# A two-layer decoder step on one core: the gated unit moved into its projection stage, its bias added on VectorE, and the norms reordered

### What is the reference?

```python
def _chunk_spatial(v, w_s, b_s):
    vp = jnp.pad(v, ...).reshape(n, nch, CHUNK, SG_GROUPS, SG_GROUP_DIM)
    w = w_s * jnp.tril(jnp.ones((CHUNK, CHUNK), w_s.dtype))
    y = jnp.einsum('gij,nkjgc->nkigc', w, vp) + b_s.T[None, None, :, :, None]
    return y.reshape(n, tp, c)[:, :t]

def _chunk_mixer(x, w_in, ln_g, ln_b, w_s, b_s, w_o):
    u, v = jnp.split(jax.nn.gelu(x @ w_in), 2, axis=-1)
    v = _layer_norm(v, ln_g, ln_b)
    return (u * _chunk_spatial(v, w_s, b_s)) @ w_o, v

for l in range(DEPTH):
    ...   # mixer: convolution and attention in layer 0, _chunk_mixer in layer 1
    xp = _layer_norm(DN_ALPHA * xp + mp, ln1_g[l], ln1_b[l])
    xp = _layer_norm(DN_ALPHA * xp + _peer(xp, ...), ln2_g[l], ln2_b[l])
    ...   # the same for the sampled tokens xs
```

### What does the change do?

The gated unit's weights are stored with V's half first, so the stage C_INC makes V in its chunks 0 to 7 and U in 8 to 15. V's means follow each chunk from chunk 2 on, its variance comes after chunk 10, its transposes and the mixing over positions after chunks 12 to 15; four of the eight blocks of the mixing come behind the last chunk. The bias is added by VectorE, which reads the mixed block from PSUM, writes it over V and then multiplies U by it; TensorE's bias products are gone. In all norms the gain is put into VectorE's division (one instruction with two multiplications), ScalarE first writes all rounded halves and then the outputs, and the low half is taken from the normed block and the bias instead of from ScalarE's output. A stage behind a norm begins with `begin`: two chunks together, all products with `xh` first and those with `xl` last. After the expert mixer the mean is taken block by block while VectorE adds the blocks, the sampled tokens' eight columns come last, and the last weight split is put behind the subtraction of the mean.

```diff
+MEANS_AT, SQUARES_AT, TURNS_AT = 2, KB + 2, KB + 4
+def spatial_by(n):
+    return min(KB, max(0, 2 * (n - TURNS_AT)))
...
@@ ScalarE
+            def rescale(n, src, bcol, dst, blocks):
+                if n in LN_OF.values():
+                    for k in blocks:
+                        e.wait_ge(ln_normed, 8 * n + k + 1)
+                        e.activation(xh[:, k, :], src[:, k, :], ACT.Identity, bias=vec[:, bcol + k:bcol + k + 1]).then_inc(x_hi, 1)
+                for k in blocks:
                     e.wait_ge(ln_normed, 8 * n + k + 1)
-                    bias, scale = vec[:, bcol + k:bcol + k + 1], vec[:, gcol + k:gcol + k + 1]
-                    if n in LN_OF.values():
-                        e.activation(xh[:, k, :], src[:, k, :], ACT.Identity, bias=bias, scale=scale).then_inc(x_hi, 1)
-                    e.activation(dst[:, k, :], src[:, k, :], ACT.Identity, bias=bias, scale=scale).then_inc(ln_out, 1)
+                    e.activation(dst[:, k, :], src[:, k, :], ACT.Identity, bias=vec[:, bcol + k:bcol + k + 1]).then_inc(ln_out, 1)
...
+            for n in range(N_INC):
+                e.wait_ge(chunk_done, C_INC + n + 1)
+                out = uv[:, (n + KB) % N_INC, :].rearrange("p (h n) -> p h n", h=2)
+                e.activation(out, pstr[:, n % 2, :, 0:HALF], ACT.Gelu_apprx_tanh).then_inc(chunk_taken, 1)
+                round_next(C_INC + n)
+                if n == SQUARES_AT - 1:
+                    squares(2, v_half, range(0, 2))
+                if n == SQUARES_AT:
+                    squares(2, v_half, range(2, KB))
+                    deviation(2)
...
@@ VectorE
                 for k in range(KB):
-                    e.tensor_tensor(src[:, k, :], src[:, k, :], rstd[:], ALU.mult).then_inc(ln_normed, 1)
-                    if split and k >= 2:
-                        split_x(split, xt, [k - 2])
+                    e.scalar_tensor_tensor(src[:, k, :], src[:, k, :], vec[:, gcol + k:gcol + k + 1], rstd[:],
+                                           ALU.mult, ALU.mult).then_inc(ln_normed, 1)
                 if split:
-                    split_x(split, xt, [KB - 2, KB - 1])
+                    for k in range(KB):
+                        e.wait_ge(ln_normed, 8 * n + k + 1)
+                        e.wait_ge(x_hi, 8 * split + k + 1)
+                        e.scalar_tensor_tensor(xl[:, k, :], src[:, k, :], vec[:, gcol + KB + k:gcol + KB + k + 1],
+                                               xh[:, k, :].bitcast(F32), ALU.add, ALU.subtract).then_inc(x_lo, 1)
...
+            def mix(g):
+                e.wait_ge(sg_done, g + 1)
                 e.tensor_tensor(uv[:, g, SEQ:N], uv[:, g, SEQ:N], sps[:, g, :], ALU.mult).then_inc(mix_ready, 1)
-            for g in range(KB):
-                e.wait_ge(sg_done, g + 1)
-                e.tensor_tensor(uv[:, g, 0:SEQ], uv[:, g, 0:SEQ], aux[:, 2 + g % 2, :], ALU.mult).then_inc(mix_ready, 1)
...
+                biased = uv[:, KB + g, 0:SEQ]
+                own.mark(e.tensor_tensor(biased.rearrange("p (t n) -> p t n", t=QT), aux[:, 2 + g % 2, :].rearrange("p (t n) -> p t n", t=QT),
+                                         spread(bs[:, g, :], 1, (P, QT, P)), ALU.add))
+                own.settle()
+                e.tensor_tensor(uv[:, g, 0:SEQ], uv[:, g, 0:SEQ], biased, ALU.mult).then_inc(mix_ready, 1)
...
@@ TensorE
+            def begin(first, base, split):
+                for r in range(2):
...
+                    for k in range(KB):
+                        if r == 0:
+                            e.wait_ge(x_hi, 8 * split + k + 1)
+                        for w in (whi, wlo):
+                            for h in range(2):
+                                e.matmul(pstr[:, r, h, 0:HALF], w[:, (first + r) % RING, k * P:(k + 1) * P],
+                                         xh[:, k, h * HALF:(h + 1) * HALF], start=k == 0 and w is whi, stop=False)
+                for r in range(2):
+                    for k in range(KB):
+                        if r == 0:
+                            e.wait_ge(x_lo, 8 * split + k + 1)
+                        for h in range(2):
+                            mm = e.matmul(pstr[:, r, h, 0:HALF], whi[:, (first + r) % RING, k * P:(k + 1) * P],
+                                          xl[:, k, h * HALF:(h + 1) * HALF], start=False, stop=k == KB - 1)
+                    mm.then_inc(chunk_done, 1)
...
+                for n, d in enumerate(BANKS):
+                    e.wait_ge(acc_taken, layer * KB + max(n + 1, 2))
+                    e.matmul(aux[:, 0, 0:HALF], c(MEAN), res[:, d, 0:HALF], start=n == 0, stop=n == KB - 1)
+                    e.matmul(aux[:, 1, 0:ND - HALF], c(MEAN), res[:, d, HALF:ND], start=n == 0, stop=False)
...
-                    e.matmul(dst, vnt[:, g % 2, t * P:(t + 1) * P], ws[:, g, :], start=True, stop=False)
-                    mm = e.matmul(dst, c(ONES, P, 1), bs[0:1, g, :], start=False, stop=True)
+                    mm = e.matmul(dst, vnt[:, g % 2, t * P:(t + 1) * P], ws[:, g, :], start=True, stop=True)
                 mm.then_inc(sg_done, 1)
+            for n in range(N_INC):
+                if n == 0:
+                    begin(C_INC, taken(C_INC), 3)
+                elif n > 1:
+                    chunk(C_INC + n, taken(C_INC) + n, n % RING)
+                if MEANS_AT <= n < MEANS_AT + KB:
+                    mm = mean_block(uv[:, KB:2 * KB, :], n - MEANS_AT, aux[:, 0:2])
...
+                if n == SQUARES_AT:
+                    variance(2)
+                if n == TURNS_AT:
+                    turn(0)
+                    turn(1)
+                    e.wait_ge(ws_masked, 1)
+                for g in range(spatial_by(n - 1), spatial_by(n) if n + 1 < N_INC else KB):
+                    spatial(g)
+                    if g + 2 < KB:
+                        turn(g + 2)
```

More of the change, by code:

```diff
@@ L640, in residual @@
                         e.wait_ge(ln_out, 8 * LN_OF[n] + k + 1)
+                        e.wait_ge(x_lo, 8 * n + k + 1)
                     e.tensor_scalar(res[:, k, :], xt[:, k, :], ALPHA, None, ALU.mult).then_inc(res_ready, 1)
@@ L719, in round_x, with squares @@
                     e.activation(xh[:, k, :], src[:, k, :], ACT.Copy).then_inc(x_hi, 1)
-            def norm(n, src, gcol, bcol, dst):
-                for k in range(KB):
+            def squares(n, src, blocks):
+                for k in blocks:
                     e.wait_ge(ln_centred, 8 * n + k + 1)
@@ L727, in norm, with deviation @@
                     e.activation(sq[:, k % 2, :], src[:, k, :], ACT.Square).then_inc(ln_sq, 1)
+            def deviation(n):
                 e.wait_ge(ln_var, 8 * n + 8)
                 e.activation(halves(rstd[:]), aux[:, 2:4, 0:HALF], ACT.Sqrt, bias=vec[:, V_EPS:V_EPS + 1]).then_inc(ln_root, 1)
-                for k in range(KB):
-                    e.wait_ge(ln_normed, 8 * n + k + 1)
-                    bias, scale = vec[:, bcol + k:bcol + k + 1], vec[:, gcol + k:gcol + k + 1]
-                    if n in LN_OF.values():
-                        e.activation(xh[:, k, :], src[:, k, :], ACT.Identity, bias=bias, scale=scale).then_inc(x_hi, 1)
-                    e.activation(dst[:, k, :], src[:, k, :], ACT.Identity, bias=bias, scale=scale).then_inc(ln_out, 1)
+            def rescale(n, src, bcol, dst, blocks):
[3 more added lines that the diff above has]
+                        e.activation(xh[:, k, :], src[:, k, :], ACT.Identity, bias=vec[:, bcol + k:bcol + k + 1]).then_inc(x_hi, 1)
+                for k in blocks:
+                    e.wait_ge(ln_normed, 8 * n + k + 1)
+                    e.activation(dst[:, k, :], src[:, k, :], ACT.Identity, bias=vec[:, bcol + k:bcol + k + 1]).then_inc(ln_out, 1)
+            def norm(n, src, bcol, dst):
+                squares(n, src, range(KB))
+                deviation(n)
+                rescale(n, src, bcol, dst, range(KB))
             e.wait_ge(setup_in, 64)
@@ L814, in _ @@
             round_stage(C_WO0, N_WO)
-            norm(0, res, V_LN, V_LN + 8, xt)
+            norm(0, res, V_LN + 8, xt)
             def peer(layer):
@@ L918, in peer @@
                     round_next(C_MIX[layer] + slot)
-                    if slot == 0:
+                    if slot == 1:
                         e.wait_ge(row_turned, layer + 1)
@@ L941, in _ @@
             peer(0)
[L942 to L950, removed]
-                if g >= 2:
-                    e.wait_ge(mix_ready, KB + g - 1)
-                    round_x(uv, [g - 2])
+            norm(1, res, V_LN + 24, xt)
@@ new lines, in take_turned @@
+            def take_turned(g):
+                e.wait_ge(st_done, g + 1)
+                if g >= 2:
+                    e.wait_ge(sg_done, g - 1)
+                e.activation(vnt[:, g % 2, :], aux[:, g % 2, :], ACT.Copy).then_inc(st_ready, 1)
+            v_half = uv[:, KB:2 * KB, :]
+            for n in range(N_INC):
[8 more added lines that the diff above has]
+                    deviation(2)
```

(147 more changed lines are left out.)

### What did one profiled run look like?

One profiled execution on the slowest core, in us unless ns is written; L12 is line 12 of the kernel. 1 busy time (PEld: TensorE's weight loads), 2 busy tenths in 40 slices (PEclk: granted clock), 3 DMA queues, 4 the chain that ended last, 5 costly groups with the idle time before them and its releaser, 6 DMA issues.

```text
span 3417.7 us, 54652 instructions
## 1 busy us (share of the span) xinstructions
PE 3289.0 (96%) x19630; PEld 3114.2 (91%) x19630; DVE 2468.0 (72%) x5134; ACT 1462.5 (43%) x2581; POOL 894.0 (26%) x690
## 2 busy tenths in 40 slices
PE   8988989999999999999998898999999999999998
PEld 7933489999999999999997788999999999999997
DVE  3243258878888878888884327888888878888887
ACT  3222233356666633333333314336666663333333
POOL 3211110010121344545441001002012234445552
PEclk9988999999999999999998879999999999999999
DMA  4254523466787999999981112247678799999994
GB/s 141 91 164 120 158 71 104 139 213 233 273 285 263 338 377 396 377 374 377 376 299 61 56 38 81 97 160 246 238 253 297 286 347 394 391 372 380 369 385 157
DMA packets 315827, 835.35 MB, mean 244 GB/s; under 512 B 32248, under 2 KB 155256, under 8 KB 311440
## 3 DMA queue, kind: packets, MB, share of 16 engines
q1 hardware_dynamic: 233472, 541.63, 45.0%
q0 software_dynamic: 82192, 291.85, 23.5%
HBM read 726.25 MB, written 107.11 MB: 244 GB/s over the span
## 4 chain that ended last, share of the span: by engine, by line
PE 91%; DVE 3%; ACT 2%; DMA 2%; issue 1%; SPq 0%; POOLq 0%; ACTq 0%; POOL 0%; DVEq 0%
PE pstr L1656 30%; PE aux L1733 16%; PE pstr L1733 16%; PE pstr L1445 15%; PE aux L1691 5%; PE pstr L1567 2%; PE pstr L1587 2%; PE aux L1476 1%; PE aux L1485 1%; DMA wraw<-in_v 1%; PE aux L1646 1%; PE pstr L1540 1%; PE aux L1787 1%; PE aux L1786 1%; DVE rstd L1000 0%
## 5 line engine op out<-in xcount | busy, mean ns | idle before, releaser
L967 DVE TENSOR_TENSOR wlo<-wraw,whi 128x1024 fp32r<-128x1024 f32 x600 | 734.0, 1224 | 596.0 <-ACT whi L699 593.5
L699 ACT ACTIVATE whi<-wraw 128x1024 fp32r<-128x1024 f32 x600 | 632.3, 1055 | 308.1 <-PE pstr L1733 198.9
L1656 PE MATMUL pstr<-xh,whi 128*128 128x392 f32 x2048 | 717.8, 350 | 0.0
L1656 PE MATMUL pstr<-xl,whi 128*128 128x392 f32 x2048 | 696.7, 340 | 0.0
L1656 PE MATMUL pstr<-xh,wlo 128*128 128x392 f32 x2048 | 695.8, 340 | 0.0
L672 POOL DMA_INDIRECT rows<-in_ur,idx x256 | 332.7, 1299 | 1378.5 <-DVE hs L1202 822.8
L672 POOL DMA_INDIRECT rows<-in_v,idx x256 | 427.9, 1672 | 425.0 <-DVE ysum L1215 324.2
L1656 PEld LDWEIGHTS pstr<-xh,whi 128*128 128x128 f32 x2048 | 385.1, 188 | 0.1
L1656 PEld LDWEIGHTS pstr<-xl,whi 128*128 128x128 f32 x2048 | 385.1, 188 | 0.0
L1656 PEld LDWEIGHTS pstr<-xh,wlo 128*128 128x128 f32 x2048 | 384.5, 188 | 0.0
L1733 PE MATMUL aux<-wth,whi 128*128 128x392 f32 x1024 | 349.9, 342 | 8.6 <-DVE wtl L1251 8.5
(11 more groups left out here) (240 smaller groups left out, 5287.0 us busy)
## 6 DMA issues: line engine op xcount, KB each, us to landing
wraw<-in_u SPq DMA_DIRECT2D x256, 512.0 KB, 4.4
wraw<-in_v SPq DMA_DIRECT2D x256, 512.0 KB, 7.6
hidden<-hid SPq DMA_DIRECT2D x256, 196.0 KB, 2.8
gates<-gst SPq DMA_DIRECT2D x28, 1792.0 KB, 8.2
hl<-hidden SPq DMA_DIRECT2D x256, 196.0 KB, 8.2
gc<-gates SPq DMA_DIRECT2D x64, 784.0 KB, 12.2
wraw<-in_w SPq DMA_DIRECT2D x88, 512.0 KB, 3.5
kv<-in_ck SPq DMA_DIRECT2D x32, 256.0 KB, 3.1
```

The costliest lines, as they stand in the source:

```text
L699: e.activation(whi[:, s % RING, :], wraw[:, s % RING, :], ACT.Copy).then_inc(w_hi, 1)
L967: e.tensor_tensor(wlo[:, s % RING, :], wraw[:, s % RING, :], whi[:, s % RING, :].bitcast(F32), ALU.subtract).then_inc(w_lo, 1)
L1656: mm = e.matmul(pstr[:, r % 2, 0, 0:ND], w[:, r, k * P:(k + 1) * P], x[:, k, 0:ND], start=k == 0 and w is whi and x is xh, stop=k == KB - ...
```

### How fast was the old version?

| what | value |
|---|---|
| median of three runs | 3419.72 us |
| profiled execution, its own time | 3419.5 us |
| its span | 3417.7 us |
| TensorE matmul busy | 3289.0 us (96%) |
| VectorE busy | 2468.0 us (72%) |
| ScalarE busy | 1462.5 us (43%) |
| chain that ended last: TensorE | 91% |
| mean granted TensorE clock | 0.973 of full speed |

### What was predicted before the run?

The prediction took TensorE to bound the kernel, leaving only the seams and their clock to gain. Gains of 40 us (gated unit), 15, 5 and 3 summed to 63 us, giving 3357 us, range 3338 to 3378.

### Did it help?

The edit saved 2.2% of the run time.

The changed kernel took 3340.31 us (median of four runs, 3337.26 to 3350.37), the kernel before 3418.97 us (also of four): a ratio of 0.9776 with a 95% interval of 0.9752 to 0.9799, or 79 us less. The forecast was 3357 us, 3338 to 3378: the direction and the range held, and the gain was larger than the 63 us to which the forecast adds up. The time lies 2 us above the lower end of the range.

What follows compares the result with a forecast made beforehand.

Steps and rivals of the forecast that it cites:

- The step that failed: Gated unit: work moved between the chunks of U should keep a clock near 1.00, instead of much of it at 0.50.
- the unit's part: Seam between the gated unit's projection and the output stage: of 76 us some 36 stay, 40 us gained.
- The bias products: Gated unit's mixing: four bias products of 0.72 us per block go away from its 5.6 us of mixing.
- The tail: Gated unit, behind the last chunk: four blocks mixed, rounded and split there, estimated to cost 10 us.
- the variance with its wait: Gated unit: variance with TensorE waiting for ScalarE's squares, estimated to cost 9 us.
- two more mean blocks: Gated unit: two mean blocks, estimated to cost 2 us.
- The mixing: Gated unit: a block's remaining 3.7 us at half clock becomes about 1.9 at full clock, 15 us for eight blocks.
- The three starts behind a norm: Stages behind norms: with high products first, two chunks done about 5 us sooner; three stages begin so, 15 us gained.
- The mean and the weight split behind the expert mixer of layer 0: Layer 0, behind the expert mixer: mean overlaps the additions and the weight split leaves the chain, 5 us gained.
- The end: End of the kernel, behind the expert mixer: 3 us gained.
- The forecast's first step: Whole kernel: TensorE never waits inside the stages, so only the seams between stages, and their clock, can be gained.
- The forecast's rival: Last six chunks: TensorE waits, clock falls to 0.50; 36 us plus 30 us of waits, 3423 us; chance of slower 0.02.

### Why the forecast had the side and the range right, but not the main cause

**The cause of the gain.** The largest part came from taking the one-row bias products off TensorE. With the unit inside its stage, putting them back cost 33 us (3372.8 against 3340.3 us); with the unit behind its stage, taking them off gave 36 us (3395.4 to 3359.0 us). Moving the unit into the stage is worth 19 us with the bias on VectorE and 23 us with the products. The norms give 22 us (3417.1 to 3395.4 us). 36, 19 and 22 make 77 us of the 79 measured. Between two fixed points of the traces, the end of the second projection chunk and the end of the third output chunk, the bias products cost 34 us inside the stage (162.0 against 128.1 us) and 38 behind it (179.6 against 141.4), and the place 13 us with the bias on VectorE (141.4 against 128.1) and 18 with the products: the ranking is the same, but the worth of the place is known only as 13 to 23 us. Most of the 33 to 36 us is the form of the product: with 128 rows instead of one, the same 32 products gave back 25 us inside the stage and, as the only edit to the kernel before, 29 us (3417.3 to 3388.0 us). The small rest between the 128-row products and VectorE's addition, 8 us by the medians and 4 us between those two points, is not clear of the intervals (0.9790 and 0.9776, each good to about 0.002).

**The step that failed.** The forecast said that the work, once between the chunks, would run at a clock near 1.00 because of its place. The place alone does not do that. With the one-row products put back between the chunks the granted clock fell to 0.50 there, with TensorE waiting for nothing, and one chunk of 48 products took 7.98 us instead of 5.74. With the products gone but the mixing left behind its stage, the granted clock went from a mean of 0.66 in one window of 15 us to 1.00 in the next. With 128-row products in the old place the mixing began at half clock after the idle norm and was at full clock 3 us later. So the clock fell over the idle norm, and the one-row products kept it low.

**What was luck.** The clock did stay at 1.00 in the changed kernel, but because the same change took the one-row products away; with the norms and the move alone, and the products kept, the gain was 44 us (3417.1 to 3372.8 us), not 63. The forecast had the products as a part of the price, not as what held the clock down. That the time lies inside the range, 2 us from its lower end, says little for the sum: the unit's part was 14 us too small.

**The bias products were under-priced.** The forecast took them off at 0.72 us each, 23 us in all at half clock, and halved the rest for the clock. That term was too small, since the mixing products paid for their neighbours as well: 0.72 us beside a one-row product, 0.43 us beside a 128-row one at the same half clock, 0.22 us at full clock. A block forecast at 1.9 us took 1.33 (0.89 of mixing and 0.44 of transposes).

**The sum for the unit.** Forecast: 36 of 76 us stay, 40 gained; measured between fixed points of the two traces: 53.7 us gained. The tail was forecast at 10 us and took 11, the variance with its wait 9 and took 8 (1886.6 to 1894.6 us), two more mean blocks 2 and took 1.8. The mixing was forecast at 15 and took 6.2 us inside the stage: besides the price of a block, four of the eight blocks were counted twice, there and in the tail. And the output stage starts at full clock: 126 products took 15.4 us, so the 144 of its first three chunks would take 17.6 us at that rate, where they took 19.7 in the kernel before.

**The norms.** Forecast 23 us, measured 22, but the terms differ. The three starts behind a norm, with two chunks together and the high products first, were put at 15 us; by the traces they are worth 13, and making the two chunks one after the other again costs those same 13 us in the trace (19 us by the medians, 3359.6 against 3340.3 us; the other 6 have no place in the trace). The mean and the weight split behind the expert mixer of layer 0 were put at 5 us and brought 9: the mean ended 8.5 us after the last expert product instead of 17.9 us. The end was put at 3 us and brought 1, since there the mean before ran at full clock (7.26 us instead of 9.78) and no weight split stood ahead of it. The forecast's first step, that TensorE never waits inside the stages, is too wide: it holds for the projections and the output, but in the attention of the kernel before TensorE waits 16.4 us for VectorE and 12.3 us for ScalarE. The changed kernel has the same waits there.

**The way it could have been slower.** The forecast's rival, TensorE waiting between the last chunks and the clock falling to 0.50 there, did not occur: the clock stayed at 1.00 and the waits for VectorE's mixing were 2.6 us. Between the chunks the clock fell in one kernel only, the one with the one-row products there, and it fell without a wait.

### What carries over to other kernels?

A row of "busy" TensorE says neither how fast it runs nor that its weight loads overlap: read the time of one product beside the clock, and ask why a small product takes as long as it does. A bias added as a product of one row between full products was dear here, 33 to 36 us for 32 of them; where the bias can lie in all partitions, the identity gave the same sum for 0.22 us each, or another engine adds it when it reads the result, as VectorE did here. When a change moves work and takes some away as well, undo each by itself, since here the part that looked like a detail was the larger.

### What did the runs show of the hardware that was not expected?

Around each one-row product the weight load stopped running ahead. Loads of the kernel with the one-row products inside the stage, at full clock, and loads of the changed kernel, which has 128-row products alone (start us, us):

```profile
1904.82 0.29 PEld L1871 LDWEIGHTS aux<-bs,cst 1*128 1x128 f32 x2
1905.23 0.30 PEld L1870 LDWEIGHTS aux<-ws,vnt 128*128 128x128 f32 x2
```

```profile
1912.48 0.97 PEld L1874 LDWEIGHTS aux<-ws,vnt 128*128 128x128 f32 x8
```

In the first, 0.12 us lie between the end of a product's loads and the next ones; in the second, eight loads follow each other without a gap. At half clock the gap was 0.22 us, and the waits of the weight loads list 34 of them:

```profile
PEld aux L1871 <- issue: 4.2, 19, 0.2
PEld aux L1870 <- issue: 3.4, 15, 0.2
```

With 128 rows in place of the one, the list has a single wait at these two lines. The load itself was not shorter for one row: 257 ns against 259 ns there. The Trainium skill, "TensorE: Matmul & The Clock Gate", section "LDWEIGHTS (loading the stationary operand)", says that a load with few rows takes as long as a full one; the trace agrees. The Trainium skill on the same page, in "Why this matters for your kernels", puts a single product with 32 rows at the time of one with 128. The trace does not speak against it: in turn, a one-row product took 0.41 us and a full one beside it 0.42. What it adds is that both are slower in turn than full products among themselves, at 0.22 us.

The granted clock fell although TensorE waited for nothing: the matmul row was busy 15.00 of 15.00 us in each window in which it fell, and what the engine did before the fall was one-row and 128-row products in turn. The Trainium skill says on the same page, in "What's actually happening", that the clock gate is set by how busy TensorE has been recently; the runs agree only if busy is not read off the profile's matmul row. Whether the single row itself or the stopped weight loads lowered the clock was not separated.
